# A transformer block kernel on eight cores: the second recurrence gate on the off-diagonal quadrants of TensorE, and bias rows loaded for two partitions and spread by TensorE

## The chip, the cores and the metric

The kernel runs as one program on all 8 cores of one Trainium2 chip. No data passes between the cores: each computes 64 of the 512 tokens and repeats the work that a token needs from the tokens before it. The metric is the device time of the slowest core, in microseconds; the profile is one execution of that core (core 3), measured by the hardware profiler. Cores 0 to 3 lie on one die, cores 4 to 7 on the other.

## The reference

One layer of a hybrid streaming encoder over x of 512 x 1024:

```
xn = rmsnorm(x);  proj = xn @ w_in + b_in          # lru_x, lru_g, q, k, v, g_lru, g_attn
xc = conv(lru_x)                                   # causal, width 4
r, i = sigmoid(xc_blk @ w_rg + b_rg), sigmoid(xc_blk @ w_ig + b_ig)   # 16 blocks of 64 x 64
a = exp(8 * r * log_sigmoid(lru_L)); u = sqrt(1 - a*a) * i * xc
h = scan(a, u);  y_lru = h * gelu(lru_g)
y_attn = sliding-window attention(q, k, v)         # rms-normed heads, rope, window of 128
x1 = x + (sig(g_lru) * (y_lru @ w_o_lru) + sig(g_attn) * (y_attn @ w_o_attn)) @ w_out
y  = x1 + PEER(rmsnorm(x1))   # 8 heads pick 16 of 16384 experts per token; rows of u_emb, v_emb are gathered
```

Everything is float32. The two parts of this case are the block-diagonal gates r and i, and the biases that are added along a row (b_in of kv, q, lru_g, g_lru, g_attn, and the two head gains).

## The kernel before, in words

**Layout.** Each core holds the recurrence's input for up to 512 tokens, channels on partitions: 8 tiles of 128 channels x 512 tokens (`xc`, `rb`, `ib`). Attention, the output projections and PEER are done for the core's own 64 tokens with `folded`: the 64 tokens are the stationary operand and the two halves of 1024 output columns go to partitions 0 to 63 and 64 to 127 of one PSUM bank. All weights stream from HBM as 512 KB slabs in `SLAB_ORDER` through a ring of 17 places; SyncE (SP) issues the loads in that order and waits for a place to come free only.

**Order.** There is no scheduler: each of the five engines has its own hand-written list and they meet at semaphores. TensorE's list is: three matmuls on zeros (L1120), `first_tile`, `lru_tile(1)`, the sum of squares for the rms (L1127), the kv projection (L1114), then alternately `lru_tile(m)` (24 matmuls, L1079 and L1055), `folded` projections (L1101) and `lru_gates(m)` (L1090), with the attention heads' transposes (L1154, L1159), scores (L1168) and the rest between them.

**The gates.** For tile m, `lru_gates` makes four matmuls of 64 x 64 weights by 64 x 512 (`gw`, two gates g, two halves h of the partitions). Gate g goes to bank 2 + g; half h is read from partitions 64h to 64h+63 and written to the same partitions. ScalarE (`gate_sigmoids`, L494, L495) then applies the sigmoid and per-channel bias to each bank, 128 x 512 at a time, and signals `gate_sig`; GpSimd multiplies i by xc (L424), ScalarE and VectorE make a, the root and the scan from it later (`decay`, `square`, `root`, `scan`).

**The front.** `x` arrives in 8 parts of 256 KB (L386, into `ib`). ScalarE rounds each to `x_hi` (L481), VectorE makes the remainder `x_lo` (L666), GpSimd and ScalarE square them (L415, L483), VectorE sums the squares and TensorE's `first_tile` (L1064, L1069) follows part by part. ScalarE's list begins with a table load, one small exp, `upper(0)` (L474, the weights' upper part) and then the eight `x_hi`.

**The bias rows.** `row` is 128 x 2688 words: the kv bias repeated on 128 partitions, four biases with one half on partitions 0 to 63 and the other on 64 to 127, and two gains. It is one load of 1344 KB on SP's list between slabs ("q", 5) and ("lru", 3) (L394), and is first read by VectorE's `add_bias("kv")` (L737) after `conv(1)`. Of the 128 partitions only two contents differ: 0 to 63 are alike, 64 to 127 are alike.

Of the kernel before, what the change touches and what calls it, by code (L numbers as in the profile page):

```python
# [137 lines left out]
def build(nc, x_t, x_own, real, slabs, gates_w, sub_keys, vecs, rows, mats, lates, late_halves,  # L138
          u_emb, v_emb, out):
    with ExitStack() as ctx:  # L140
# [64 lines left out]
        q_t = sb("q_t", [P, 4, P], F32, heads)  # L205
        heads.close()
        turned = ExitStack()
        p_t = sb("p_t", [P, SCORES, P], F32, turned)
# [3 lines left out]
        sb("after_heads", [P, 4 * HALF], F32, mid)  # L212
        sc = sb("sc", [P, SCORES, NEAR], F32, mid)
        head_tmp = sc[:].rearrange("p k t -> p (k t)")[:, 0:HALF]
        rope_tmp = sc[:].rearrange("p k t -> p (k t)")[:, HALF:HALF + 4 * 8 * ROPE_HALF]\
# [49 lines left out]

        STAT, INV_RMS, OUT_BANK = 5, 4, 1

# [7 lines left out]
        x_loaded = [sem(f"x_loaded{k}") for k in range(KB)]  # L276
        vec_loaded, mat_loaded, row_loaded = sem("vec_loaded"), sem("mat_loaded"), sem("row_loaded")
        real_loaded, gw_loaded, h1_loaded = sem("real_loaded"), sem("gw_loaded"), sem("h1_loaded")
        keys_loaded, halves_loaded = sem("keys_loaded"), sem("halves_loaded")
# [83 lines left out]
        @block.sync  # L363
        def _(sp):
            sp.dma_start(vec[:], vecs).then_inc(vec_loaded, 16)
            for i, key in enumerate(SLAB_ORDER):
# [24 lines left out]
                if i == SLAB["lru", 2]:  # L391
                    sp.dma_start(gw[:], gates_w).then_inc(gw_loaded, 16)
                if i == SLAB["q", 5]:
                    sp.dma_start(row[:], rows).then_inc(row_loaded, 16)  # L394
                if i == SLAB["lru", 4]:
# [68 lines left out]
        def _(act):  # L464
            step = Steps(act, act_step)
            a = nc.scalar.activation
            act.wait_ge(lam_e, 1)
            a(lam[:, 1, :], lam[:, 0, :], ACT.Exp).then_inc(lam_e, 1)
            def upper(m):
                act.wait_ge(*loaded(("lru", m)))  # L470
                if m >= 2:

                    act.wait_ge(lru_done, m - 1)
                a(w_hi[:, m % 2, :], place(("lru", m)), ACT.Copy).then_inc(w_hi_ready, 1)  # L474

            upper(0)

            act.wait_ge(vec_loaded, 16)
# [10 lines left out]
            def gate_sigmoids(m):  # L489
                if m >= PLACES:  # L490

                    act.wait_ge(h_ready, m - PLACES + 1)
                act.wait_ge(gate_mm, m + 1)
                a(rb[:, m % PLACES, :], bank[2][:], ACT.Sigmoid, bias=col("b_rg", m))  # L494
                a(ib[:, m, :], bank[3][:], ACT.Sigmoid, bias=col("b_ig", m)).then_inc(gate_sig, 1)  # L495

# [124 lines left out]
        def _(dve):  # L621
# [200 lines left out]
            for m in range(KB):  # L822
# [7 lines left out]
                if m == 1:  # L830
                    dve.wait_ge(row_loaded, 16)
                    add_bias("kv", kv[:], of_near)
# [209 lines left out]
        def _(pe):  # L1042
# [40 lines left out]
            def lru_gates(m):  # L1083
                if m:
                    pe.wait_ge(gate_sig, m)
                pe.wait_ge(gw_loaded, 16)
                pe.wait_ge(conv_ready, m + 1)
                for g, h in ((0, 0), (1, 1), (0, 1), (1, 0)):
                    at = slice(HALF_P * h, HALF_P * (h + 1))
                    last = mm(bank[2 + g][at, :], gw[at, g, m, :], xc[at, m % PLACES, :], start=True, stop=True)  # L1090
                last.then_inc(gate_mm, 1)
# [27 lines left out]
            pe.wait_ge(consts_ready, 1)  # L1119
            for _ in range(3):  # L1120
                mm(bank[7][:], zeros[:, 0:P], zeros, start=True, stop=True)
            first_tile()
            lru_tile(1)
            pe.wait_ge(ss_ready, 1)
            squares = rb[:, PLACES - 1, :]
# [338 lines left out]
```

## Time and profile before

| | |
|---|---|
| three runs, median | 391.4 us (389.26 to 400.26) |
| profiled execution, its own time | 390.52 us |
| its span, core 3, first to last instruction | 388.7 us |
| spans of the 8 cores | 379.2 to 388.7 us |
| busy on core 3 | PE 258.8, VectorE 240.7, GpSimd 175.5, ScalarE 88.4 us |
| DMA | 117.44 MB, 302 GB/s over the span |

The span has two halves. Up to about 168 us the block's dense part runs; from there on GpSimd issues gathers of expert rows and the rest waits for them. Below, "records" are the trace's lines: a float32 matmul leaves two records on PE and two on PEld (the weight load), so "x8" at L1090 is one call of `lru_gates`, and "x16" at L1101 is eight matmuls. A few records can be missing. An instruction's idle time is only worth something where that engine's work is what ends last.

### The profile page before, as it was taken

What the parts mean: (1) busy time and instruction counts of PE and PEld (TensorE: products, weight loads), DVE (VectorE), ACT (ScalarE), POOL (GpSimd) and SP (SyncE); (2) the same over time, 40 slices, a digit from 0 to 9 for tenths busy, and PEclk for the clock granted to TensorE, in tenths of its full rate; (3) what the DMA queues carried; (4) which work ended last, traced back from release to release, by engine and by line L of the source; (5) the groups of instructions that cost most, each with busy time, mean ns of one, the idle gap of its engine ahead of it and who ended that gap; (6) DMA issues with size and microseconds to landing.
All of it is one profiled execution on the core that took longest, in us unless ns stands there. A gap on an engine that the chain in (4) does not pass through costs nothing.

```text
span 388.7 us, 3624 instructions; the slowest of 8 cores (379.2 to 388.7 us)
## 1 busy us (share of the span) xinstructions
PE 258.8 (67%) x1240; PEld 116.8 (30%) x1240; DVE 240.7 (62%) x490; ACT 88.4 (23%) x143; POOL 175.5 (45%) x154
## 2 busy tenths in 40 slices
PE   5799999999989989994364360740924606318176
PEld 1484554565733346783000110100101101001031
DVE  0988958989999932669955517947055082460550
ACT  2803062194877510335110000110000000000000
POOL 1622062316114000058646767567566575775640
PEclk9599999999999878887576585575675975958669
DMA  6999999999469999949999999999999999999991
GB/s 144 352 324 345 333 327 337 336 315 304 185 193 300 336 338 345 319 123 298 340 303 294 304 309 338 315 339 316 309 339 317 330 322 327 335 321 319 312 389 56
DMA packets 32858, 117.44 MB, mean 302 GB/s; under 512 B 3652, under 2 KB 3908, under 8 KB 32584
## 3 DMA queue, kind: packets, MB, share of 16 engines
q0 software_dynamic: 18432, 67.12, 52.6%
q1 hardware_dynamic: 14408, 50.10, 39.2%
q8 instruction: 10, 0.16, 0.2%
q14 instruction: 8, 0.07, 0.1%
HBM read 116.94 MB, written 0.26 MB: 302 GB/s over the span
## 4 chain that ended last, share of the span: by engine, by line
DMA 41%; PE 27%; DVE 13%; issue 11%; POOL 5%; ACT 1%; SPq 0%; POOLq 0%; DVEq 0%; ACTq 0%
DMA ring<-v_emb,expert 9%; DMA rows_early<-u_emb,expert 8%; DMA ring<-u_emb,expert 7%; DMA rows_in<-v_emb,expert 6%; DMA rows_in<-u_emb,expert 6%; PE bank L1079 5%; PE bank L1212 4%; PE bank L1101 4%; DMA rows_early<-v_emb,expert 3%; POOL rows_in L457 3%; DVE xc L706 3%; PE bank L1090 2%; PE bank L1055 2%; POOL ring L457 2%; DMA ib<-x_t 2%
## 5 line engine op out<-in xcount | busy, mean ns | idle before, releaser
L996 DVE CUSTOM_DVE_ANT_0 ring<-ring,x_wide 128x1024 f32<-128x1024 f32 x26 | 31.9, 1226 | 45.8 <-DMA ring<-u_emb,expert 45.2
L1316 PE MATMUL bank<-ring,w_sel 128*64 128x512 f32 x100 | 31.7, 759 | 42.2 <-DVE w_sel L1010 36.3
L408 POOL TENSOR_TENSOR w_lo<-ring,w_hi 128x1024 fp32r<-128x1024 f32 x8 | 20.4, 2545 | 61.8 <-ACT w_hi L474 57.9
L1316 PE MATMUL bank<-rows_early,w_sel 128*64 128x512 f32 x64 | 23.1, 834 | 33.2 <-DVE w_sel L1010 27.6
L457 POOL DMA_INDIRECT rows_in<-u_emb,expert x21 | 19.8, 945 | 53.8 <-DVE expert L973 42.9
L1316 PE MATMUL bank<-rows_in,w_sel 128*64 128x512 f32 x76 | 23.9, 753 | 26.8 <-DVE w_sel L1010 25.6
L596 ACT ACTIVATE acts<-dots 128x8 f32<-128x8 f32 x8 | 1.7, 210 | 169.4 <-DVEq L999 169.4
L996 DVE CUSTOM_DVE_ANT_0 rows_in<-rows_in,x_wide 128x1024 f32<-128x1024 f32 x21 | 25.4, 1232 | 19.1 <-DMA rows_in<-u_emb,expert 18.8
L457 POOL DMA_INDIRECT ring<-u_emb,expert x26 | 24.7, 952 | 18.4 <-issue 5.9
L457 POOL DMA_INDIRECT ring<-v_emb,expert x25 | 28.0, 1118 | 8.0 <-issue 6.8
L1101 PE MATMUL bank<-ring,xg_near 128*64 128x512 f32 x128 | 29.2, 598 | 0.0
L1316 PEld LDWEIGHTS bank<-ring,w_sel 128*64 128x64 f32 x100 | 7.1, 165 | 67.6 <-DVE w_sel L1010 39.8
L457 POOL DMA_INDIRECT rows_in<-v_emb,expert x19 | 21.7, 1141 | 9.4 <-issue 4.9
L706 DVE SCALAR_TENSOR_TENSOR xc<-lru_in,vec,xc 128x512 f32<-128x512 f32 x24 | 22.7, 948 | 0.8
L1079 PE MATMUL bank<-x_hi,w_hi 128*128 128x512 f32 x56 | 22.5, 403 | 0.0
L1079 PE MATMUL bank<-x_lo,w_hi 128*128 128x512 f32 x56 | 21.9, 391 | 0.0
L424 POOL TENSOR_TENSOR ib<-ib,xc 128x512 f32<-128x512 f32 x8 | 12.1, 1507 | 21.8 <-ACT ib L495 21.8
L457 POOL DMA_INDIRECT rows_early<-v_emb,expert x16 | 18.6, 1161 | 6.4 <-issue 5.4
L1316 PEld LDWEIGHTS bank<-rows_early,w_sel 128*64 128x64 f32 x64 | 4.2, 168 | 51.3 <-DVE w_sel L1010 29.5
L1316 PEld LDWEIGHTS bank<-rows_in,w_sel 128*64 128x64 f32 x76 | 4.9, 157 | 44.3 <-DVE w_sel L1010 26.9
L1273 PE MATMUL bank<-ring,after_lower 128*64 128x128 f32 x256 | 18.1, 307 | 0.0
L996 DVE CUSTOM_DVE_ANT_0 rows_early<-rows_early,x_wide 128x1024 f32<-128x1024 f32 x9 | 11.0, 1226 | 10.3 <-DMA rows_early<-u_emb,expert 10.1
(235 smaller groups left out, 502.0 us busy)
## 6 DMA issues: line engine op xcount, KB each, us to landing
ring<-slabs SPq DMA_DIRECT2D x75, 512.0 KB, 17.9
rows_early<-slabs SPq DMA_DIRECT2D x8, 512.0 KB, 10.2
ib<-x_t SPq DMA_DIRECT2D x8, 256.0 KB, 8.2
row<-rows SPq DMA_DIRECT2D x1, 1344.0 KB, 22.2
keys<-sub_keys SPq DMA_DIRECT2D x1, 1024.0 KB, 21.6
gw<-gates_w SPq DMA_DIRECT2D x1, 512.0 KB, 16.2
rows_wide<-slabs SPq DMA_DIRECT2D x1, 512.0 KB, 4.5
ring<-u_emb,expert POOLq DMA_INDIRECT x26, 11.6
```

The lines of the kernel that those rows point to most:

```text
L408: pool.tensor_tensor(w_lo[:, m % 2, :], place(("lru", m)), w_hi[:, m % 2, :].bitcast(F32), ALU.subtract).then_inc(w_lo_ready, 1)
L424: pool.tensor_tensor(ib[:, m, :], ib[:, m, :], xc[:, m % PLACES, :], ALU.mult).then_inc(gated, 1)
L457: pool.indirect_dma_start(rows_of(i), None, (u_emb, v_emb)[table], bass.IndirectOffsetOnAxis(expert[:, r, GROUPS * h2 + g:GROUPS * h2 + g ...
L706: ins = v.scalar_tensor_tensor(out=xc[:, m % PLACES, :], in0=src[:, k:k + T], scalar=w[k], in1=xc[:, m % PLACES, :], op0=ALU.mult, op1=ALU ...
L996: v.tensor_tensor_reduce(slot, slot, x_wide[:], 1.0, 0.0, ALU.mult, ALU.add, dots[:, batch % 2, g:g + 1]).then_inc(dot_done, 1)
L1055: last = mm(bank[m % 2][:], w_lo[:, m % 2, cols_of(k)], x_hi[:, k, :], start=False, stop=(k == KB - 1))
L1079: mm(bank[m % 2][:], w_hi[:, m % 2, cols_of(k)], x_part[:, k, :], start=(k == 0 and x_part is x_hi), stop=False)
L1090: last = mm(bank[2 + g][at, :], gw[at, g, m, :], xc[at, m % PLACES, :], start=True, stop=True)
L1101: last = mm(bank[BANK[name]][OWN * h:OWN * (h + 1), :], x(k), w[:, HALF * h:HALF * (h + 1)], start=(k == 0), stop=(k == KB - 1))
L1212: last = mm(bank[QUARTER_BANK[name][p]][OWN * h:OWN * (h + 1), 0:QUARTER], x(k), w[:, at:at + QUARTER], start=(k == 0), stop=(k == KB - 1))
L1273: last = mm(bank[QUERY_BANK[r % 2][p]][OWN * h:OWN * (h + 1), 0:P], hg_t[:, TURNED[4 * half_k + n], :], w[:, P * (2 * n + h):P * (2 * n + ...
L1316: last = mm(bank[OUT_BANK][OWN * h:OWN * (h + 1), :], w_sel[:, batch % 2, g, :], rows_of(i)[:, HALF * h:HALF * (h + 1)], start=(batch == 0 ...
```

## The change

- The second gate (g = 1, bank 3) writes the other half's partitions: the half on partitions 0 to 63 goes to 64 to 127 and the reverse. The four matmuls of a tile then use R0/C0, R1/C1, R0/C1, R1/C0 in this order (g, h) = (0,0), (0,1), (1,0), (1,1); before, the order was (0,0), (1,1), (0,1), (1,0).
- ScalarE's sigmoid of that gate becomes two activations of 64 x 512, each reading one half of the bank and writing the other half's partitions. The signal is on the second.
- The load of `row` is gone. Two small loads stand first on SP's list, ahead of `vec`: `row_pair`, rows 0 and 64 of the bias matrix (2 x 2688), and `pair_eye` (2 x 128), which has ones for partitions 0 to 63 in its first row and for 64 to 127 in its second.
- TensorE makes one matmul on zeros in place of three, then waits for the two loads and makes six matmuls `pair_eye` by `row_pair` (2 partitions deep, 512 columns, the last 128) into banks 2 to 7.
- ScalarE copies the six banks into `row`: two ahead of `upper(0)`, four between it and the first `x_hi`. TensorE waits for all six before it writes bank 5 again; VectorE's `add_bias("kv")` waits for them in place of the load.

```diff
@@ sync
+            sp.dma_start(row_pair, rows.rearrange("(h t) n -> h t n", h=2)[:, 0, :]).then_inc(row_loaded, 16)
+            sp.dma_start(pair_eye, late_halves[:, EYE:EYE + P]).then_inc(row_loaded, 16)
             sp.dma_start(vec[:], vecs).then_inc(vec_loaded, 16)
...
-                if i == SLAB["q", 5]:
-                    sp.dma_start(row[:], rows).then_inc(row_loaded, 16)
@@ scalar
+            def spread_rows(chunks):
+
+                for c in chunks:
+                    n = min(HALF, N_ROW - HALF * c)
+                    act.wait_ge(row_mm, c + 1)
+                    a(row[:, HALF * c:HALF * c + n], bank[ROW_BANK + c][:, 0:n], ACT.Copy).then_inc(row_spread, 1)
+
...
+            spread_rows(range(2))
             upper(0)
+            spread_rows(range(2, ROW_CHUNKS))
...
-                a(ib[:, m, :], bank[3][:], ACT.Sigmoid, bias=col("b_ig", m)).then_inc(gate_sig, 1)
+                for h in range(2):
+                    at, other = (slice(HALF_P * n, HALF_P * (n + 1)) for n in (h, 1 - h))
+                    last = a(ib[at, m, :], bank[3][other, :], ACT.Sigmoid,
+                             bias=vec[at, VEC["b_ig"] + m:VEC["b_ig"] + m + 1])
+                last.then_inc(gate_sig, 1)
@@ vector
-                    dve.wait_ge(row_loaded, 16)
+                    dve.wait_ge(row_spread, ROW_CHUNKS)
@@ tensor
-                for g, h in ((0, 0), (1, 1), (0, 1), (1, 0)):
-                    at = slice(HALF_P * h, HALF_P * (h + 1))
-                    last = mm(bank[2 + g][at, :], gw[at, g, m, :], xc[at, m % PLACES, :], start=True, stop=True)
+                for g, h in ((0, 0), (0, 1), (1, 0), (1, 1)):
+                    at, to = (slice(HALF_P * n, HALF_P * (n + 1)) for n in (h, (h + g) % 2))
+                    last = mm(bank[2 + g][to, :], gw[at, g, m, :], xc[at, m % PLACES, :], start=True, stop=True)
...
-            for _ in range(3):
-                mm(bank[7][:], zeros[:, 0:P], zeros, start=True, stop=True)
+            mm(bank[7][:], zeros[:, 0:P], zeros, start=True, stop=True)
+            pe.wait_ge(row_loaded, 32)
+            for c in range(ROW_CHUNKS):
+                n = min(HALF, N_ROW - HALF * c)
+                mm(bank[ROW_BANK + c][:, 0:n], pair_eye, row_pair[:, HALF * c:HALF * c + n], start=True, stop=True)\
+                    .then_inc(row_mm, 1)
             first_tile()
             lru_tile(1)
+            pe.wait_ge(row_spread, ROW_CHUNKS)
```

ScalarE's list from its start, before (`lam` is the small exp, `w_hi` is `upper(0)`, `xc` and `rb` hold squares of x):

```order
L468 ACT_TABLE_LOAD
L468 ACTIVATE lam<-lam 128x8
L474 ACTIVATE w_hi<-ring 128x1024
L481 ACTIVATE x_hi<-ib,vec 128x512 x8
L483 ACTIVATE xc<-ib 128x512 x2
```

The same place after the change:

```order
L474 ACT_TABLE_LOAD
L474 ACTIVATE lam<-lam 128x8
L480 ACTIVATE row<-bank 128x512 x2
L487 ACTIVATE w_hi<-ring 128x1024
L480 ACTIVATE row<-bank 128x512 x3
L480 ACTIVATE row<-bank 128x128
L496 ACTIVATE x_hi<-ib,vec 128x512 x8
```

Six copies out of PSUM now stand ahead of the first `x_hi`, two of them ahead of `w_hi` too.

TensorE's list from its start after the change, with what each matmul waits for (before, L1121 stood three times and first_tile followed at once):

```order
L1139 MATMUL bank<-hn 128x512 [waits consts_ready]
L1143 MATMUL bank<-pairs 128x512 [waits row_loaded]
L1143 MATMUL bank<-pairs 128x512 x4
L1143 MATMUL bank<-pairs 128x128
L1083 MATMUL bank<-x_hi,w_hi 128x512 [waits x_hi_ready,w_hi_ready]
```

Two matmuls on zeros are gone, six matmuls from two partitions and one wait for a load have come in front of the first tile.

## Rows read from the trace of the kernel before

**Rows 1.** The chain of work that ended last: start us, us, what.
```profile
9.73 0.73 ACT x_hi L481
...
46.49 1.86 PE bank L1090 x8
48.35 3.58 PE bank L1101 x16
...
75.20 1.43 PE bank L1090 x6
76.90 1.54 PE bank L1168 x28
...
84.14 0.70 DVE lru_in L699
...
137.52 4.61 PE bank L1212 x24
...
168.67 1.11 POOL rows_in L457
```

**Rows 2.** Waits, 15 to 84 us: engine line waited for: us, times, longest.
```profile
ACT rb L494 <- PE bank L1090: 23.6, 4, 13.5
...
DVE lru_in L699 <- PE bank L1055: 4.3, 1, 4.3
...
DVE sc L788 <- PE bank L1168: 0.9, 1, 0.9
```

**Rows 3.** Stretches: us, busy PE, PEld, DVE, ACT, POOL, clock, DMA share, GB/s.
```profile
20.00:40.00 20.00, 20.00 (x84) 12.59 (x84) 16.42 (x31) 3.04 (x4) 5.19 (x2) 0.97 0.99 332
...
100.00:120.00 20.00, 18.34 (x94) 8.93 (x92) 19.20 (x26) 15.46 (x22) 3.03 (x2) 1.00 0.57 175
```

**Rows 4.** Weight loads of one call of lru_gates: start us, us, engine, line.
```profile
46.42 0.20 PEld L1090 LDWEIGHTS bank<-xc,gw 64*64 64x64 f32 x4 [0.35 <-issue]
46.90 0.14 PEld L1090 LDWEIGHTS bank<-xc,gw 64*64 64x64 f32 x2 [0.29 <-issue]
47.33 0.14 PEld L1090 LDWEIGHTS bank<-xc,gw 64*64 64x64 f32 x2 [0.29 <-issue]
```

**Rows 5.** ScalarE from 75 to 78 us: start us, us, engine, line.
```profile
75.73 0.59 ACT L523 ACTIVATE q_t<-bank 128x512 f32<-128x512 f32 x1
77.12 0.69 ACT L494 ACTIVATE rb<-bank,vec 128x512 f32<-128x512 f32 x1 [0.80 <-PE bank L1090]
77.71 0.68 ACT L495 ACTIVATE ib<-bank,vec 128x512 f32<-128x512 f32 x1
```

**Rows 6.** The start on core 3, all engines in order of time.
```profile
1.52 5.49 PE L1121 MATMUL bank<-hn 128*128 128x512 f32 x6 [1.52 <-DVE hn L628]
...
6.99 1.06 ACT L474 ACTIVATE w_hi<-ring 128x1024 fp32r<-128x1024 f32 x1 [3.73 <-DMA ring<-slabs]
...
10.43 5.37 POOL L415 TENSOR_TENSOR xc<-ib 128x512 f32<-128x512 f32 x4
10.49 8.51 DVE L666 SCALAR_TENSOR_TENSOR x_lo<-ib,vec,x_hi 128x512 fp32r<-128x512 f32 x8 [7.48 <-ACT x_hi L481]
...
18.50 2.88 SPq L394 DMA_DIRECT2D row<-rows  x1
```

**Rows 7.** The matmuls on zeros on core 2, whose span is the shortest.
```profile
1.52 4.30 PE L1121 MATMUL bank<-hn 128*128 128x512 f32 x6 [1.52 <-DVE hn L628]
```

**Rows 8.** SP's issue of a load for two partitions: ns min/median/max.
```profile
L375 SPq DMA_DIRECT2D after_lower<-late_halves x1: 311/311/311, 98.8 to 98.8; - x1
```

**Rows 9.** DMA issues: count, KB each, median us from issue to landing.
```profile
row<-rows SPq DMA_DIRECT2D x1, 1344.0 KB, 22.2
...
vec<-vecs SPq DMA_DIRECT2D x1, 65.0 KB, 1.9
```

**Rows 10.** A matmul two partitions deep: ns min/median/max, first and last start.
```profile
L1239 PE MATMUL bank<-rows_wide,after_lower x2: 693/741/789, 129.4 to 130.0; 2*128 2x512 f32 x2
```

**Rows 11.** The first reader of row: ns min/median/max, first and last start.
```profile
L737 DVE SCALAR_TENSOR_TENSOR kv<-bank,tok_rms,row x1: 746/746/746, 45.1 to 45.1; 128x512 f32<-128x512 f32 x1
```

More of the change, by code:

```diff
@@ L206, in build @@
         heads.close()
+        pairing = ExitStack()
+        pairs = sb("pairs", [P, 4 * HALF + SCORES * NEAR], F32, pairing)
+        pairing.close()
         turned = ExitStack()
@@ L213, in build @@
         sc = sb("sc", [P, SCORES, NEAR], F32, mid)
+        row_pair, pair_eye = pairs[0:2, 0:N_ROW], pairs[0:2, N_ROW:N_ROW + P]
         head_tmp = sc[:].rearrange("p k t -> p (k t)")[:, 0:HALF]
@@ L266, in build @@
         STAT, INV_RMS, OUT_BANK = 5, 4, 1
+        ROW_BANK, ROW_CHUNKS = 2, (N_ROW + HALF - 1) // HALF
         early_ready = [sem(f"early_ready{i}") for i in range(len(EARLY))]
@@ L277, in build @@
         vec_loaded, mat_loaded, row_loaded = sem("vec_loaded"), sem("mat_loaded"), sem("row_loaded")
+        row_mm, row_spread = sem("row_mm"), sem("row_spread")
         real_loaded, gw_loaded, h1_loaded = sem("real_loaded"), sem("gw_loaded"), sem("h1_loaded")
```

## The prediction

> **What bounds the kernel now.** I read the chain of waits first, then the waits by stretch, then the engines' rows in time, and last the order lists of both kernels.
>
> The chain [rows 1] has four stretches. Up to about 16 us it is the front: the load of x, the first x_hi on ScalarE at 9.73, then VectorE's x_lo. From there to 84.1 it is TensorE alone, piece after piece, with the gate calls of 1.86 us among them. From 84.1 to 137.5 it is mostly VectorE. Then TensorE projects and PEER chooses; at 168.67 the gathers begin, and from there to the end the chain is nearly all transfers and their issue. The change touches nothing behind 137.5, so what is gained or lost at 137.5 shifts the rest unchanged. Only the first 137 us have to be worked out.
>
> **The gates.** A call takes 1.86 us [rows 1]. Its weight loads [rows 4] show how: four records at once at 46.42, two more at 46.90, two at 47.33. Records come in pairs 0.43 us apart, and eight records make four pairs, 1.72 us, plus about 0.14 us at the seam. So already two gate matmuls run side by side, R0/C0 with R1/C1, and the second pair repeats the same two quarters behind them. After the change all four matmuls have a quarter each. If all four run side by side, two steps of 0.43 and the seam are left: 1.0 us, 0.86 us less per call. Bounds from rows: nothing gained (the pairs stay as they are) and 0.93 (half of 1.86). I take 0.86, since every combination of two that occurs runs at full overlap: different rows and columns [rows 4]; same columns, different rows in the scores, where 28 records of 128 columns take 1.54 us [rows 1], 0.055 us each, while a record of 512 columns that is alone takes 0.43 and a quarter of that, 0.11, would be one at a time; same rows, different columns in L1101, 16 records in 3.58 us [rows 1], 0.22 each, half of the 0.43. No row has four at once.
>
> What of it reaches the end:
> - Calls 0, 1, 2 (the first at 46.49, [rows 1]) lie in TensorE's unbroken stretch: 3 x 0.86 = 2.6 us.
> - Call 3 at 75.20 is followed by the scores, which need ScalarE's q_t, done at 75.73 + 0.59 = 76.32 [rows 5]; the scores begin at 76.90 [rows 1]. At most 76.9 - 76.4 = 0.5 us. So TensorE is 3.1 us ahead at the scores.
> - VectorE has to follow. It waits 4.3 us for tile 3's last matmul (two calls stand ahead of it, so 1.72 us earlier) and then not again until the scores, 0.93 us [rows 2]. So without that last wait it is 1.72 + 0.93 = 2.65 us ahead, less than TensorE's 3.1. **Gain at 84 us: 2.65.**
> - Calls 4 to 7 are bought on TensorE but VectorE sets the pace: it is busy 19.2 of 20 us from 100 to 120 [rows 3]. Worth nothing, unless VectorE had slack: then at most 4 x 0.86.
>
> **The third activation.** The nearest rows are the two gate sigmoids, 77.12 to 77.71 start to start [rows 5]: 0.59 us for 128 x 512. A 64 x 512 one has the same columns per partition. Bounds 0.3 (half) and 0.59; I take 0.59 for each, so i is ready 0.86 - 0.59 = 0.3 us sooner than before where TensorE gates it, and up to 0.59 later where ScalarE does. Behind it on ScalarE stand the next upper(m), the decays and the square roots, and for these VectorE and TensorE wait. ScalarE is idle in each round of the first 84 us (four waits for a gate call, 23.6 us in all, [rows 2]), and from 100 to 120 it is busy 15.5 of 20 [rows 3], with VectorE the later one. I price it at nothing; without that cover it is 0.59 us each time, 8 x 0.59 = 4.7 in all.
>
> **The bias load.** It takes SP 2.88 us at 18.50 [rows 6] and lands 22.2 us later [rows 9], at 40.7, while its first reader comes at 45.1 [rows 11]. Its 1344 KB are 4.1 us at 332 GB/s [rows 3]. Nobody waits for it, and nobody in 15 to 84 us waits for a slab: what VectorE waits for there is TensorE [rows 2]. So: worth nothing; bounds 0 and 4.1.
>
> **The new start.** Here the change costs.
> - SP: two loads for two partitions ahead of vec. Such an issue is 0.31 us [rows 8], with a gap of some 0.06 between issues: 0.7 us later for vec, the first slab and all of x. Their landing isn't shown; the nearest is vec, 1.9 us after issue [rows 9], so both land near 3.2.
> - TensorE: three matmuls on zeros take 5.49 us on core 3 [rows 6], 1.7 each. That is the 1.2 GHz level (4 x 512 columns at 1.2 GHz are 1.71), although the granted clock stands at 1.00 in that stretch; on core 2 they take 4.30 [rows 7], as the last of them ran near the faster level. A matmul two partitions deep is no cheaper: its records begin 0.6 us apart and last 0.7 [rows 10]. So the zeros end at 3.2, chunk 0 at 4.9, chunk 1 at 6.6. If the clock rises near 7 us, the rest at 0.86 end at 9.6; if not, at 12.2.
> - ScalarE: it copies chunk 0 and 1 by 7.3, makes w_hi at 7.0 + 0.7 = 7.7 to 8.7 [rows 6], then the four others at about 0.6 each (the same row class), to 10.8. The first x_hi starts there instead of 9.73 [rows 1]: 1.1 us late. In the cold case it is 12.8, 3.1 us late.
> - From there part is caught up. Before, ScalarE paused for x; now all of x has landed when it comes to it. VectorE's x_lo run at about 1.45 us each while GpSimd squares beside it (5.37 us), and 0.75 each later; eight take 8.51 [rows 6]. GpSimd's squares move to 11.1 to 16.5. From 11.5, three and a half x_lo until 16.5 and the rest at 0.75 end at 19.9 against 19.0. TensorE and the sum of squares follow that.
>
> **Cost of the start: 1.2 us**; bounds 0.7 (SP's shift alone) and 3.1 (cold to the end, nothing caught up).
>
> **Sum against the profiled execution:** 390.5 - 2.65 + 1.2 = 389.1 us. That execution lies 0.9 us below the median of the three runs shown (391.4), so the sum carries that doubt too.
>
> **The rivals.**
> - *Same bank, one after the other.* In the new order (0,0) writes bank 2 from row half R0 and (0,1) writes bank 2 from R1, next to each other; likewise (1,0) and (1,1) in bank 3. Before, neighbours from different row halves always wrote different banks, here and in the scores. If two row halves can't write one bank at a time, then (0,0) runs alone, (0,1) with (1,0), and (1,1) alone: three steps of 0.86 and the seam, 2.7 us, 0.85 more than before. Calls 0 to 3 all lie on TensorE's path: 390.5 + 3.4 + 1.2 = **395.1**; with all four apart (3.6 us a call) 398.6. For it: no row shows two row halves in one bank. Against it: within each column half the two rows' outputs are in different banks here too, as in the scores. It decides the sign as soon as a call takes more than about 1.45 us. The Trainium skill (TensorEngine Tiling (Array Packing), Restrictions and Gotchas) speaks for this rival: row tiles are to write different banks and can't use one bank at the same time. No row of this trace shows such a pair, so the trace neither agrees nor disagrees.
> - *The pairs stay pairs.* Four streams of moving data and four of output might be more than two steps allow, and the call stays at 1.86: 390.5 + 1.2 = **391.7**.
> - *The start costs its upper bound.* The clock stays at 1.2 GHz through all six matmuls, or the two small loads land late: 390.5 - 2.65 + 3.1 = **391.0**. For it: on core 3 the three matmuls on zeros never sped up [rows 6]. Against it: they did on core 2 [rows 7], and ScalarE's pauses for x absorb part.
> - *The traffic taken away counts.* DMA is at 0.99 of its share from 20 to 40 us [rows 3], and 4.1 us less of it could bring everything forward: at most 389.1 - 4.1 = **385.0**. Against it: nobody waits for a slab there.
>
> **How the numbers follow.** Four side by side with the start as summed 0.50; same bank 0.13; pairs stay 0.12; start at its bound 0.17; traffic counts 0.08. The likeliest gives 389.1, by itself 387.5 to 391. The range reaches down to 386.0 and up to 395.3, which takes in the first rival and leaves out most of the last and the case of four apart. Against the profiled time 2% is 7.8 us (about what a measurement of this kernel can tell from no change), so faster means under 382.7 and slower over 398.3: faster 0.02, same 0.94, slower 0.04 (most of it four matmuls apart).
>
> **What would show it.** A call of lru_gates near 1.0 us, with its eight weight loads in two groups, shows the quarters at work; 1.86 the pairs; 2.7 the bank. The first x_hi between 10.3 and 11.5 on core 3, and the last row copy just ahead of it, show the start. The scores' end should come 1.5 to 2 us sooner than 78.44, VectorE's wait at tile 3 should stay near 4 us, and its 0.93 us ahead of the scores' shift should be gone. The gathers should begin near 167.2. Wrong would be: ScalarE late for decays, so that VectorE waits between 84 and 137; or TensorE waiting for the sum of squares at 28 us.

## The result, and the profile after

The changed kernel against the one before, on one chip: **0.9935 times the time, 95% interval 0.9911 to 0.9959**, that is 2.5 us less, against the 1.4 us forecast (389.1 from 390.5). The difference is within the 2% that the prediction took as the limit. In ten of the 19 runs the cores of one die ran slower, which makes the median of all 393.8 where the other nine lie from 386.99 to 389.8, and since the profiled execution is one of the ten, with cores 0 to 3 the slower ones, the rows below are of cores 4 to 7. The kernel before is read on the same cores.

The stretch from 40 to 60 us on the page's core 3 and on core 4 (busy PE, PEld, DVE, ACT, POOL, then granted clock, DMA share, GB/s):

```profile
40.00:60.00 20.00, 20.00 (x82) 10.91 (x79) 14.51 (x31) 7.21 (x9) 4.96 (x3) 0.81 0.99 319
40.00:60.00 20.00, 20.00 (x96) 11.24 (x94) 16.65 (x29) 9.03 (x11) 8.04 (x4) 1.00 1.01 318
```

TensorE never pauses on either, but core 3 gets through 82 matmul records and core 4 through 96. The granted clock is 0.81 on the one and 1.00 on the other, so this difference is not the kernel's. From the profile's page:

```profile
span 392.0 us, 3656 instructions; the slowest of 8 cores (382.1 to 392.0 us)
...
PE 266.8 (68%) x1248; PEld 123.1 (31%) x1248; DVE 238.2 (61%) x490; ACT 98.1 (25%) x157; POOL 177.4 (45%) x154
...
DMA packets 32722, 116.09 MB, mean 296 GB/s; under 512 B 3640, under 2 KB 3898, under 8 KB 32574
```

1.35 MB of 117.44 are gone; ScalarE is 9.7 us busier, for the six copies and eight more activations.

**The start**, core 4, from the list of all engines in order of time (start us, us, engine, line, what):

```profile
0.75 0.35 SPq L371 DMA_DIRECT2D pairs<-rows  x1
...
1.44 0.36 SPq L373 DMA_DIRECT2D vec<-vecs  x1
...
1.52 2.08 PE L1139 MATMUL bank<-hn 128*128 128x512 f32 x2 [1.52 <-DVE hn L647]
...
3.53 9.33 PE L1143 MATMUL bank<-pairs 2*128 2x512 f32 x12
...
7.83 1.05 ACT L487 ACTIVATE w_hi<-ring 128x1024 fp32r<-128x1024 f32 x1
...
11.27 4.48 POOL L421 TENSOR_TENSOR xc<-ib 128x512 f32<-128x512 f32 x4
...
12.46 0.77 ACT L480 ACTIVATE row<-bank 128x512 f32<-128x512 f32 x2 [1.11 <-PE bank L1143]
```

ScalarE's x_hi and VectorE's x_lo after the change, and then x_lo before, all on core 4:

```profile
13.11 5.00 ACT L496 ACTIVATE x_hi<-ib,vec 128x512 fp32r<-128x512 f32 x8
```
```profile
13.87 6.40 DVE L685 SCALAR_TENSOR_TENSOR x_lo<-ib,vec,x_hi 128x512 fp32r<-128x512 f32 x8 [9.59 <-ACT x_hi L496]
```
```profile
10.10 8.39 DVE L666 SCALAR_TENSOR_TENSOR x_lo<-ib,vec,x_hi 128x512 fp32r<-128x512 f32 x8 [7.09 <-ACT x_hi L481]
```

And the chain that ended last on core 4 after the change, up to 29 us (start, us, what):

```profile
3.60 8.84 PE bank L1143 x10
...
12.46 0.45 ACT row L480
...
13.23 0.62 ACT x_hi L496
...
28.63 0.79 PE bank L1151 x8
```

The six matmuls two partitions deep take 9.33 us, and from 4.54 us on their weight loads stand 0.85 us apart up to the last: the 1.2 GHz level all the way. The first x_hi comes at 13.1 on each of the eight cores, against 7.1 to 10.0 before (9.73 on core 3, [rows 1]). This time is on the chain.

**A gate call**, core 4, the weight loads and then TensorE (before: [rows 4] and 1.86 us in [rows 1]):

```profile
46.78 0.21 PEld L1109 LDWEIGHTS bank<-xc,gw 64*64 64x64 f32 x8 [0.35 <-issue]
```
```profile
46.79 1.09 PE L1109 MATMUL bank<-xc,gw 64*64 64x512 f32 x8
47.81 3.65 PE L1120 MATMUL bank<-ring,xg_near 128*64 128x512 f32 x16
```

Eight weight loads in 0.21 us where there were three groups, and the next work begins 1.02 us after the call. ScalarE, which waits for the call's result, starts its sigmoid 1.15 us after the call's start (47.94 us), where before it was 1.99 us (47.34 after 45.35): 0.84 us less by an engine that waits.

**VectorE's waits**, core 4, 15 to 84 us (us in all, times, longest), after:

```profile
DVE lru_in L718 <- PE bank L1074: 2.6, 1, 2.6
DVE lru_in L718 <- ACT inv_rms L502: 0.9, 1, 0.9
```

The 4.3 us at tile 3 [rows 2] are 2.6, and the wait for the scores, 0.9 us, is gone. TensorE ends the scores at 75.8 on this core, 1.6 us sooner than before.

**ScalarE around call 3**, core 4 (before: [rows 5]):

```profile
73.55 0.59 ACT L542 ACTIVATE q_t<-bank 128x512 f32<-128x512 f32 x1
74.11 0.69 ACT L509 ACTIVATE rb<-bank,vec 128x512 f32<-128x512 f32 x1
74.81 1.38 ACT L512 ACTIVATE ib<-bank,vec 64x512 f32<-64x512 f32 x2
76.21 0.72 ACT L519 ACTIVATE xc<-rb,lam 128x512 f32<-128x512 f32 x1
```

From rb's start to ScalarE's next instruction behind the gate it is 2.10 us now.

A few points in time carry the rest. All are means over cores 4 to 7, in us from the span's start: the first matmul of the sum of squares, VectorE's first operation on tile 5, the end of its second y_t (where the chain leaves VectorE), the first gather.

| | squares | tile 5 | 2nd y_t | gather |
|---|---|---|---|---|
| before | 27.2 | 83.2 | 136.5 | 166.5 |
| after | 28.5 | 82.0 | 134.4 | 163.4 |

So the start cost 1.2 on these cores (1.3 as a mean over all eight), the stretch to tile 5 gave 2.5 (56.0 to 53.5 us on each of these cores), and the stretch behind it 0.9 (53.3 to 52.4). At the second y_t the net is 2.2. Between there and the gathers another 0.9 appeared, in work that the change doesn't touch; over all traces of this case this piece varies from 27.2 to 29.7 us as a mean over the eight cores, and it is 27.5 in e2, without the gate half, so I give it no cause.

Within the 2.5 us, counted from the squares on core 4: VectorE starts tile 3 1.70 us sooner, which is two shorter calls. It loses 0.3 up to tile 4, as one of its instructions takes 1.06 us in place of 0.75 (shown below at e4), and gains 1.1 up to tile 5, 0.94 of it the wait for the scores.

### The profile page after: what moved, and what is told of

It reads as the page before. It is cut to its first block, busy times and chain, and to the rows that moved or that the text cites. A ratio compares the mean times of both kernels' runs of the same rounds, so it can differ in the third digit from the quotient of the medians.

```text
span 392.0 us, 3656 instructions; the slowest of 8 cores (382.1 to 392.0 us)
## 1 busy us (share of the span) xinstructions
PE 266.8 (68%) x1248; PEld 123.1 (31%) x1248; DVE 238.2 (61%) x490; ACT 98.1 (25%) x157; POOL 177.4 (45%) x154
## 4 chain that ended last, share of the span: by engine, by line
PE 42%; DMA 32%; issue 10%; POOL 8%; DVE 6%; ACT 1%; DVEq 0%; POOLq 0%
DMA ring<-u_emb,expert 10%; PE bank L1120 9%; PE bank L1098 8%; DMA ring<-v_emb,expert 6%; DMA rows_in<-u_emb,expert 6%; DMA rows_early<-u_emb,expert 4%; PE bank L1074 4%; PE bank L1340 4%; PE bank L1236 3%; DMA rows_early<-v_emb,expert 3%; DMA rows_in<-v_emb,expert 3%; POOL rows_in L463 3%; PE bank L1109 2%; POOL ring L463 2%; PE bank L1143 2%
## 5 line engine op out<-in xcount | busy, mean ns | idle before, releaser
L1340 PE MATMUL bank<-ring,w_sel 128*64 128x512 f32 x100 | 30.7, 742 | 43.9 <-DVE w_sel L1029 38.2
L414 POOL TENSOR_TENSOR w_lo<-ring,w_hi 128x1024 fp32r<-128x1024 f32 x8 | 19.7, 2465 | 70.6 <-ACT w_hi L487 65.4
L1340 PE MATMUL bank<-rows_in,w_sel 128*64 128x512 f32 x76 | 21.8, 696 | 29.0 <-DVE w_sel L1029 26.5
L1015 DVE CUSTOM_DVE_ANT_0 rows_in<-rows_in,x_wide 128x1024 f32<-128x1024 f32 x21 | 25.5, 1226 | 21.4 <-DMA rows_in<-u_emb,expert 20.9
L1120 PE MATMUL bank<-ring,xg_near 128*64 128x512 f32 x128 | 35.3, 703 | 0.0
L463 POOL DMA_INDIRECT ring<-v_emb,expert x25 | 29.0, 1160 | 9.5 <-issue 7.1
L463 POOL DMA_INDIRECT ring<-u_emb,expert x26 | 24.3, 936 | 18.8 <-DMA ring<-v_emb,expert 4.6
L1098 PE MATMUL bank<-x_hi,w_hi 128*128 128x512 f32 x56 | 24.6, 440 | 0.0
L463 POOL DMA_INDIRECT rows_early<-v_emb,expert x16 | 20.7, 1295 | 7.1 <-issue 4.2
L1098 PE MATMUL bank<-x_lo,w_hi 128*128 128x512 f32 x56 | 23.9, 427 | 0.0
L430 POOL TENSOR_TENSOR ib<-ib,xc 128x512 f32<-128x512 f32 x8 | 13.2, 1650 | 20.4 <-ACT ib L512 20.4
L725 DVE SCALAR_TENSOR_TENSOR xc<-lru_in,vec,xc 128x512 f32<-128x512 f32 x24 | 19.8, 826 | 0.8
L1297 PEld LDWEIGHTS bank<-ring,after_lower 128*64 128x64 f32 x256 | 16.6, 156 | 1.6 <-issue 1.1
## 6 DMA issues: line engine op xcount, KB each, us to landing
rows_early<-slabs SPq DMA_DIRECT2D x8, 512.0 KB, 10.3
keys<-sub_keys SPq DMA_DIRECT2D x1, 1024.0 KB, 20.4
```

The source lines that it names most:

```text
L414: pool.tensor_tensor(w_lo[:, m % 2, :], place(("lru", m)), w_hi[:, m % 2, :].bitcast(F32), ALU.subtract).then_inc(w_lo_ready, 1)
L430: pool.tensor_tensor(ib[:, m, :], ib[:, m, :], xc[:, m % PLACES, :], ALU.mult).then_inc(gated, 1)
L463: pool.indirect_dma_start(rows_of(i), None, (u_emb, v_emb)[table], bass.IndirectOffsetOnAxis(expert[:, r, GROUPS * h2 + g:GROUPS * h2 + g ...
L725: ins = v.scalar_tensor_tensor(out=xc[:, m % PLACES, :], in0=src[:, k:k + T], scalar=w[k], in1=xc[:, m % PLACES, :], op0=ALU.mult, op1=ALU ...
L1015: v.tensor_tensor_reduce(slot, slot, x_wide[:], 1.0, 0.0, ALU.mult, ALU.add, dots[:, batch % 2, g:g + 1]).then_inc(dot_done, 1)
L1098: mm(bank[m % 2][:], w_hi[:, m % 2, cols_of(k)], x_part[:, k, :], start=(k == 0 and x_part is x_hi), stop=False)
```

## The experiments

The theory as it stood after the comparison: calls 0 to 3 give what was summed; the start costs what ScalarE's copies delay; traffic is worth nothing. Its rivals: TensorE itself is late at the start, whatever ScalarE does; the traffic counts; the third activation costs something on the path; and the 0.9 behind tile 5 is either the shorter calls 4 to 7 or a different meeting of VectorE with GpSimd. Ratios are against the kernel before on the same chip. Three chips were used: e1 to e4, e5 to e8 and e9 to e12 each shared one. Where stretches are given for "cores at full clock", these are the cores with a granted clock of 1.00 from 40 to 84 us.

### The two halves apart: e1_gates_only, e2_rows_only

e1 is the kernel before with the gates' part of the diff alone; e2 is the change with the gates put back (the matmuls shown here, and the sigmoid as one activation again):

```diff
-                for g, h in ((0, 0), (0, 1), (1, 0), (1, 1)):
-                    at, to = (slice(HALF_P * n, HALF_P * (n + 1)) for n in (h, (h + g) % 2))
-                    last = mm(bank[2 + g][to, :], gw[at, g, m, :], ...)
+                for g, h in ((0, 0), (1, 1), (0, 1), (1, 0)):
+                    at = slice(HALF_P * h, HALF_P * (h + 1))
+                    last = mm(bank[2 + g][at, :], gw[at, g, m, :], ...)
```

> The gate half of the change alone (matmuls on four quarters, three activations); the bias rows are loaded as before. Theory A (the gates gain 2.65 us up to the scores, VectorE collides less often with GpSimd after that, and the new start gives 1.3 us back): the start's milestones stand where they stood before (first x_hi near 7 to 10 us), VectorE's second y_t ends about 3.3 us sooner than before and the time falls by 3.3 to 4.2 us, ratio 0.989 to 0.992, faster than the whole change. Rival B (the traffic taken away is what gained): 0.995 or above. Rival C (the third activation delays VectorE): y_t less than 2 us sooner.

> The bias half alone: two small loads, six matmuls, six copies at the start, gates as before. Theory A: first x_hi at 13.1 us on every core, sum of squares 1.3 us later, second y_t 1.0 to 1.5 us later than before, ratio 1.002 to 1.004. Rival B (less traffic gains): ratio under 0.998.

Measured: e1 0.9951 [0.9919, 0.9983], e2 1.0038 [1.0013, 1.0064]. e1's second y_t lies at 133.0 to 134.0 on cores 4 to 7, some 3.2 us sooner than before, with squares at 27.3 (mean of all cores). e2's squares lie at 28.55, 1.4 us later than before, its first x_hi at 13.1 on every core, and the two later stretches are those of before, 56.0 and 53.3, on the six cores at full clock. By these points the two halves add up: one costs 1.4 to 1.5, the other gives 3.2 to 3.4.

The times say less. e1's fell by 1.9 us and not by 3.3 or more, and 0.9951 is the figure that was named for rival B, the traffic; that e1 beats the whole change (0.9935) wasn't seen either. What speaks against rival B is not e1's time but e2, which moves the same few bytes as the change: its time rose by the 1.5 us that its second y_t is late, so no gain by the traffic shows before or behind that point. Where the rest of e1's 3.2 us went stays open.

### What the start waits for: e3_late_copies, e11_late_again

The whole change, with ScalarE's six copies moved from ahead of the first x_hi to behind its squares of x:

```diff
-            spread_rows(range(2))
             upper(0)
-            spread_rows(range(2, ROW_CHUNKS))
...
+            spread_rows(range(ROW_CHUNKS))
             act.wait_ge(ms_ready, 1)
```

> The whole change, but ScalarE's six copies stand behind its squares of x, where it waits about 9 us for the rms, in place of ahead of x_hi. Theory A' (the start's cost is ScalarE's queue: x_hi waits for the copies, these for matmuls at the 1.2 GHz level): first x_hi back near 8 to 10.5 us, sum of squares at 27.3 to 28 in place of 28.5, time 0.6 to 1.2 us under the whole change. Rival D (TensorE itself is what is late: its row matmuls end at 12.7, and the first tile begins behind them at the slow clock): the sum of squares stays at 28.3 or later and the time equals that of the whole change.

> The whole change with late copies, once more, beside the change itself on one chip. Theory A': 1.0 to 1.5 us under the change (0.3 to 0.4%), ratio to before 0.990 to 0.993. Rival: the same as the change, as TensorE and the gathers take the gain back.

ScalarE of e3 on core 4:

```profile
7.48 1.06 ACT L487 ACTIVATE w_hi<-ring 128x1024 fp32r<-128x1024 f32 x1 [2.94 <-DMA ring<-slabs]
8.45 1.32 ACT L494 ACTIVATE x_hi<-ib,vec 128x512 fp32r<-128x512 f32 x2
...
17.78 2.68 ACT L480 ACTIVATE row<-bank 128x512 f32<-128x512 f32 x6
```

The sum of squares, TensorE on core 4, in e3 and in the change:

```profile
27.10 1.02 PE L1150 MATMUL bank<-ones,rb 128*128 128x1 f32 x8 [0.45 <-DVE rb L696]
```
```profile
28.47 0.95 PE L1151 MATMUL bank<-ones,rb 128*128 128x1 f32 x8
```

TensorE's six matmuls are as they were, ending near 12.9, yet all 1.4 us came back: as a mean over the cores the squares are at 27.1, as before the change. So it was the place of the copies in ScalarE's list that cost, and the six matmuls with the copies out of the way cost nothing in sum.

It did not come back through x_hi alone. Four points of the start, means over the eight cores; the second is where TensorE's records of 512 columns change from 0.43 to 0.23 us apart, that is from the 1.2 to the 2.4 GHz level:

| | first x_hi | 2.4 GHz from (range) | VectorE has summed the squares | TensorE starts on them |
|---|---|---|---|---|
| before | 8.3 | 20.4 (18.5 to 21.5) | 25.9 | 27.1 |
| after | 13.1 | 20.2 (18.5 to 21.8) | 27.9 | 28.5 |
| e3 | 8.9 | 18.8 (17.4 to 22.0) | 26.7 | 27.1 |
| e6 (below) | 10.1 | 20.9 (19.7 to 22.4) | 27.0 | 28.0 |

Before the change the squares were ready 0.3 to 1.8 us before TensorE came to them, so TensorE ended last there on every core. That slack took up part of the delay of x_hi. In e3 TensorE works without a pause from 1.52 to 16 us (in the change it stands still for 1.1 us at 12.9), its faster level comes 1.4 us sooner on average, and on five of the eight cores it now waits for the squares (0.45 us on core 4). What six late matmuls would cost with the faster level at its old time, no run shows.

Times: e3 0.9928 [0.9900, 0.9957]; e11, the same kernel on another chip, 0.9962 [0.9926, 0.9999], outside the 0.990 to 0.993 expected, beside the change itself at 0.9994 (e12, below). The distance of the two, 0.3% or 1.2 us, is what was expected, but their intervals overlap. By its points in time this is the version to keep.

### The clock at the start: e6_deep_rows

The six matmuls read 128 partitions of zeros in place of the two partitions. The biases and gains are left out by this (`row` becomes zero).

```diff
-                mm(bank[ROW_BANK + c][:, 0:n], pair_eye, row_pair[:, HALF * c:HALF * c + n], ...)
+                mm(bank[ROW_BANK + c][:, 0:n], zeros[:, 0:P], zeros[:, 0:n], ...)
```

> The whole change, but the six row matmuls read 128 partitions of zeros in place of two partitions of biases (row becomes zero: the biases and gains that it holds are left out). Same count, same columns, same place. Theory A (matmuls two partitions deep don't raise the clock, deep ones do): the clock rises between 5 and 8 us as it did on four cores of before, the last of the six ends near 9 to 10 us in place of 12.7, the first x_hi starts at 10.5 to 11.5, and the second y_t comes 0.5 to 1 us sooner than in the change. Rival E (the clock stays low in the first 12 us whatever is streamed): first x_hi at 13.1, nothing moves.

TensorE and then ScalarE of e6, core 4:

```profile
3.39 5.86 PE L1143 MATMUL bank<-hn 128*128 128x512 f32 x12
```
```profile
8.29 1.72 ACT L480 ACTIVATE row<-bank 128x512 f32<-128x512 f32 x4
9.88 3.18 ACT L496 ACTIVATE x_hi<-ib,vec 128x512 fp32r<-128x512 f32 x5
```

The same twelve records in 5.86 us in place of 9.33: their spacing falls from 0.85 to 0.43 us at 5.8 us on core 4, and between 5.1 and 7.4 on the eight. The rise that the prediction assumed comes with 128 partitions of zeros and not with two partitions of biases; depth and contents changed together here, so which of them decides isn't separated. The first x_hi comes at 9.88 (9.4 to 10.4 on the eight, sooner than the 10.5 to 11.5 expected). The squares come at 28.0 (mean of all cores), only 0.5 to 0.7 sooner than in the change: TensorE pauses again behind the six, and its faster level returns at 20.9 (the table above). On the two cores at full clock the second y_t comes 0.7 sooner than in the change on this chip (e5). Time 0.9957 [0.9934, 0.9980], beside e5's 0.9973; their intervals overlap.

### The third activation: e4_one_sigmoid

The changed kernel, with the second gate's sigmoid as one activation of 128 x 512. The halves of that gate are thereby swapped in the output.

```diff
-                for h in range(2):
-                    at, other = (slice(HALF_P * n, HALF_P * (n + 1)) for n in (h, 1 - h))
-                    last = a(ib[at, m, :], bank[3][other, :], ACT.Sigmoid, bias=...)
-                last.then_inc(gate_sig, 1)
+                a(ib[:, m, :], bank[3][:], ACT.Sigmoid, bias=col("b_ig", m)).then_inc(gate_sig, 1)
```

> The whole change with the second gate's sigmoid as one activation of 128 x 512 (the two halves of i stay swapped and take the wrong bias; the work is otherwise the same), so 8 activations fewer. Theory A (ScalarE's third activation is hidden): within 0.3 us of the whole change up to the second y_t. Rival C (it costs on the path): each call up to 0.7 us sooner, the second y_t 1 us or more sooner.

ScalarE of e4 around call 3, core 4:

```profile
74.45 0.69 ACT L509 ACTIVATE rb<-bank,vec 128x512 f32<-128x512 f32 x1
75.04 0.68 ACT L510 ACTIVATE ib<-bank,vec 128x512 f32<-128x512 f32 x1
75.61 0.72 ACT L515 ACTIVATE xc<-rb,lam 128x512 f32<-128x512 f32 x1
```

From rb's start to the next work: 1.16 us, against 2.10 with the two halves. The third activation costs ScalarE 0.94 per call and not 0.59, since each of the three starts 0.70 after the one ahead of it where two full ones stand 0.58 apart. At the second y_t e4 is 0.7 us ahead of the change, between what the two theories said: squares to tile 5 takes 53.1 (53.5 in the change), tile 5 to the second y_t 52.1 (52.4).

But none of this 0.7 is a wait for ScalarE. VectorE starts tile 3 at the same distance from the squares in both, and from there to the second y_t it waits as long in e4 as in the change; its instructions are shorter, by 0.42 us up to tile 5 and by 0.26 behind it (core 4). One of them in the change and in e4, each with GpSimd's multiply beside it, core 4:

```profile
58.91 1.06 DVE L720 SCALAR_TENSOR_TENSOR lru_in<-real_t,vec,lru_in 128x512 f32<-128x512 f32 x1
```
```profile
58.15 1.27 POOL L430 TENSOR_TENSOR ib<-ib,xc 128x512 f32<-128x512 f32 x1
```
```profile
59.26 0.75 DVE L716 SCALAR_TENSOR_TENSOR lru_in<-real_t,vec,lru_in 128x512 f32<-128x512 f32 x1
```
```profile
57.90 1.28 POOL L430 TENSOR_TENSOR ib<-ib,xc 128x512 f32<-128x512 f32 x1
```

In the change the multiply, which needs the gate's i, still runs when VectorE's instruction starts; in e4 it ended at 59.18. The third activation reaches the path by shifting GpSimd against VectorE, which the experiments behind tile 5 take up.

The time, 0.9882 [0.9833, 0.9931] from six runs, is the lowest of all; the difference to e3 (0.9928) lies within the intervals.

### The traffic: e7_no_traffic

The gates' half alone, with the 1344 KB load left out (GpSimd zeroes `row`, so biases and gains are left out):

```diff
-                if i == SLAB["q", 5]:
-                    sp.dma_start(row[:], rows).then_inc(row_loaded, 16)
...
+            pool.memset(row[:], 0.0).then_inc(row_loaded, 1)
```

> The gate half alone, with the bias load of 1344 KB left out altogether (GpSimd writes zeros to row at the start; the biases and gains in it are left out). Theory A (nobody waited for that traffic): same milestones and the same time as the gate half alone, within 0.3%. Rival B (the traffic counts): 1 us or more under the gate half alone.

On the two cores at full clock its stretches are the change's to a tenth, 53.5 and 52.35, and the squares lie at 27.2 (27.3 in e1). So the traffic is worth nothing up to 137 us. Its time is 0.9911 [0.9883, 0.9940], 0.4% under e1's 0.9951 where at most 0.3% was expected. The two are from different chips and their intervals overlap, so this pair can't tell whether fewer bytes help behind 137 us; e2 speaks against it.

### Behind tile 5: e8_mixed, e9_before_small, e10_after_small

e8 is e3 with the four quarters for tiles 0 to 3 only, and for 4 to 7 the order of before, with one activation for each gate:

```diff
+CROSSED = 4
...
-                for g, h in ((0, 0), (0, 1), (1, 0), (1, 1)):
+                for g, h in ((0, 0), (0, 1), (1, 0), (1, 1)) if m < CROSSED else ((0, 0), (1, 1), (0, 1), (1, 0)):
...
```

e9 and e10 are the kernel before and the changed one, with GpSimd's five multiplies behind 100 us one column wide (their products are left out):

```diff
-                pool.tensor_tensor(ib[:, m, :], ib[:, m, :], xc[:, m % PLACES, :], ALU.mult)
+                w = T if m < 5 else 1
+                pool.tensor_tensor(ib[:, m, 0:w], ib[:, m, 0:w], xc[:, m % PLACES, 0:w], ALU.mult)
...
```

> A version meant to beat both: late copies, the four quarters for tiles 0 to 3 only, where TensorE sets the pace, and the old two quarters with two activations for tiles 4 to 7, where VectorE does. Theory A (past tile 3 the shorter call is worth nothing and the third activation costs a little through ScalarE): second y_t 0.3 to 1 us sooner than in the late-copies run (133.1), ratio to before 0.987 to 0.992. Rival F (the shorter calls of tiles 4 to 7 do carry part of the gain, by fewer overlaps of VectorE with GpSimd): second y_t later than 133.1.

> The kernel before, with GpSimd's five multiplies behind 100 us (i times xc of tiles 5 to 7, and the two after the root) made one column wide in place of 512: that part of the recurrence's input is left out. Theory G (VectorE's instructions take 0.9 to 1 us longer each time one of these multiplies starts beside them, and the changed kernel has one such overlap fewer): the stretch from conv(5)'s start to the end of the second y_t falls from 53.3 to about 48.6 us. Rival H (VectorE's slow instructions have another cause, a semaphore or ScalarE): it stays at 52 or more.

> The changed kernel with the same five multiplies made one column wide. Theory G: the stretch from conv(5) to the second y_t is the same as in the kernel before with narrow multiplies, within 0.4 us (0.35 of the difference lies in one earlier overlap that stays), where with the wide ones it was 0.95 us shorter (52.35 against 53.3). Rival H: the 0.95 us stay.

e8: tile 5 to the second y_t takes 52.8 us on cores 0 to 3, between the change (52.35) and before (53.3), and the second y_t comes at 133.4 on the two cores at full clock, later than the 133.1 of e3: rival F held and theory A failed. Its time is 0.9922 [0.9893, 0.9950]. So about half of the 0.95 comes with calls 4 to 7 as changed, and the rest without them.

What the 0.95 consists of shows on VectorE and GpSimd of core 4. Before:

```profile
119.35 1.67 DVE L718 SCALAR_TENSOR_TENSOR xc<-hn,xc 128x512 f32<-128x512 f32 x1
120.95 0.74 DVE L737 SCALAR_TENSOR_TENSOR sg_attn<-bank,tok_rms,row 128x512 f32<-128x512 f32 x1
...
121.80 1.70 DVE L730 TENSOR_TENSOR ib<-ib,xc 128x512 f32<-128x512 f32 x1
123.53 2.18 DVE L731 TENSOR_TENSOR_SCAN ib<-rb,ib 128x512 f32<-128x512 f32 x1
```
```profile
119.21 1.27 POOL L424 TENSOR_TENSOR ib<-ib,xc 128x512 f32<-128x512 f32 x1 [4.87 <-ACT ib L495]
121.67 2.95 POOL L429 TENSOR_TENSOR ib<-ib,xc 128x512 f32<-128x512 f32 x2 [1.20 <-ACT xc L505]
```

After the change:

```profile
117.21 1.57 DVE L736 TENSOR_TENSOR hn<-rb 128x512 f32<-128x512 f32 x1
118.82 0.69 DVE L737 SCALAR_TENSOR_TENSOR xc<-hn,xc 128x512 f32<-128x512 f32 x1
119.43 0.74 DVE L756 SCALAR_TENSOR_TENSOR sg_attn<-bank,tok_rms,row 128x512 f32<-128x512 f32 x1
120.09 0.59 DVE L744 TENSOR_TENSOR rb<-rb,carried 128x7 f32<-128x7 f32 x1
120.72 1.71 DVE L749 TENSOR_TENSOR ib<-ib,xc 128x512 f32<-128x512 f32 x1
122.46 1.22 DVE L750 TENSOR_TENSOR_SCAN ib<-rb,ib 128x512 f32<-128x512 f32 x1
```
```profile
116.82 1.42 POOL L430 TENSOR_TENSOR ib<-ib,xc 128x512 f32<-128x512 f32 x1 [1.78 <-ACT ib L512]
119.29 2.60 POOL L435 TENSOR_TENSOR ib<-ib,xc 128x512 f32<-128x512 f32 x2 [1.05 <-ACT xc L524]
```

Instructions of VectorE that take 0.69 (the scan 1.22) take 0.9 to 1.0 us more where they start while a multiply of GpSimd runs. Before, three are hit in full, 2.95 us; after, it is 0.88 + 0.43 + 1.02 = 2.33, since the second of the three multiplies falls on `sg_attn` and a short instruction. The rest is the `stats` instruction near 91 us, 1.70 us before and 1.35 after. Added over the whole stretch, what VectorE's instructions take above the shortest that the same instruction takes in before, the change, e9 and e10 is 8.35 us before and 7.41 after, and its idle time is the same: that is the 0.95.

With the multiplies narrow, before falls from 53.3 to 49.15 and the change from 52.35 to 49.3 (core 1) to 50.4 (cores 0, 2 and 3): the lead is gone. Rival H falls in both runs, but of theory G's "the same within 0.4 us" only core 1 holds; on the others the lead is turned round by 1.25 us. (Two runs of e9, 387.4 and 387.75 us, and one of e10, 386.3, give no ratio of times; before is 390.7 on that chip.) Where it turned, VectorE waits for TensorE, core 0 of e10 and of e9:

```profile
119.13 0.75 DVE L757 SCALAR_TENSOR_TENSOR sg_attn<-bank,tok_rms,row 128x512 f32<-128x512 f32 x1 [2.15 <-PE bank L1121]
```
```profile
119.38 0.75 DVE L738 SCALAR_TENSOR_TENSOR sg_attn<-bank,tok_rms,row 128x512 f32<-128x512 f32 x1 [0.52 <-PE bank L1102]
```

TensorE had held its last gate call for ScalarE's `ib`, 2.3 us in e10 and not at all in e9. So the 0.95 is a lucky meeting and no gain of the shorter calls as such. That it is the third activation which makes `ib` late in e10, and would come onto the path with a faster VectorE, is likely but not shown: no run has narrow multiplies with one sigmoid.

### The change again: e5_after_again, e12_after_third

The change itself, unaltered, on two of these chips.

> The changed kernel itself, beside the three others of this batch on one chip. Its time against before should be 0.993 to 0.996, first x_hi at 13.1 us, second y_t near 134.3 us on undisturbed cores.

> The change itself, as the partner of the run above: ratio to before 0.994 to 0.997, the sum of squares near 28.5 us against 27.1.

Measured: 0.9973 [0.9947, 0.9998] and 0.9994 [0.9960, 1.0029], both above what was expected, against 0.9935 [0.9911, 0.9959] in the first comparison. The last can't be told from no gain at all. The points in time are the same on cores at full clock (13.1 for the first x_hi, 28.5 for the squares, 53.5, 52.35). But on these two chips several cores had a granted clock of 0.88 to 0.96 from 40 to 60 us, and on those at 0.93 and below squares to tile 5 takes 55 to 59 us. Such a clock comes without the packed gates too: e9, with the gates of before, has cores at 0.89 to 0.98 and takes up to 61 us there, and e2 has two at 0.95. How far it accounts for the smaller gain in time is open.

## Why the prediction was right or wrong

- **Four side by side, 1.0 us a call: right.** 1.02 us, with the eight weight loads in one group (two were forecast). The rival of one bank falls: (0,0) and (0,1) write bank 2 from the two row halves, and the call would have been 2.7 us. The Trainium skill (TensorEngine Tiling (Array Packing), Restrictions and Gotchas) says that different row tiles can't use one bank at the same time. This case's trace doesn't agree for two that write different partitions of it, with 1.02 us a call; two that write the same partitions no run here shows.
- **Gain at 84 us, 2.65: measured 2.5, by the steps forecast.** Tile 3 starts 1.70 sooner (1.72 forecast) and the scores' 0.94 is gone; what is missing comes from the 0.3 us lost between tile 3 and tile 4, where GpSimd's multiply has moved onto an instruction of VectorE, which the working didn't have. The line "should stay near 4 us" in what would show it contradicted the working, by which 4.3 less 1.72 are left, and is wrong: 2.6.
- **The start, 1.2 us: measured 1.2 to 1.4, by another way, and so by luck.** The step that failed is "if the clock rises near 7 us, the rest at 0.86 end at 9.6". It never rose; the matmuls ended at 12.9 and the first x_hi came at 13.1, outside the 10.3 to 11.5 named. (Where it did rise, in e6, the six ended at 9.25.) That is the mechanism of the rival "the start costs its upper bound", but not its 3.1 us. The catching up was undersized: with all of x in place, x_lo took 6.40 us in place of 8.39 on core 4 and ended at 20.3, 1.8 later than before, and the squares 1.4 later. The working also let TensorE follow VectorE at the squares, where before TensorE itself was the later one by 0.3 to 1.8 us. Two errors met in one right sum.
- **Behind tile 5, worth nothing: wrong by 0.95.** VectorE did set the pace, as the row for 100 to 120 us said, and it never waited there. What the step left out is that moving ScalarE and TensorE also moves GpSimd's multiplies against VectorE's instructions; e8 has half of it with calls 4 to 7 as they were.
- **The third activation, 0.59 and hidden: mis-sized.** 0.94 per call. Hidden it is, as VectorE waits no longer for it, but by the shift of GpSimd it is 0.7 us at the second y_t (e4). Without it the gain there would have been 2.9 and not 2.2.
- **Traffic, SP's shift: right.** Nothing in 15 to 137 us (e7). SP's `vec` is issued at 1.44, 0.7 later, as summed.
- **What it comes to.** Forecast net -1.45 at 137 us, measured -2.2 there and -2.5 in time. The 0.75 between -1.45 and -2.2 is 0.95 that wasn't priced, less 0.15 on the calls and 0.05 on the start. "Gathers near 167.2" meant 1.5 sooner; on cores 4 to 7 they came 3.1 sooner, 2.2 of it by the second y_t. That the sum lay so near rests on these terms meeting, and in the two further comparisons (e5, e12) the same kernel gained only 1.1 and 0.2 us.

## What to carry to other kernels

Matmuls of 64 x 64 can run four at a time if each has its own quarter, even two into one bank when they write different partitions; what the crossed halves then cost elsewhere (here a third activation, 0.94 us a tile on ScalarE) has to be in the same sum. Work put in front of a kernel costs by the engine whose list it delays: six copies moved behind the first critical instructions of their own engine gave the whole start back. A gain or a loss without a changed wait may be nothing but two engines meeting differently: compare the durations of the same instructions, and narrow the other engine's work once before counting on it.

## What the runs showed of the hardware

- Matmuls two partitions deep, twelve records back to back over 9.3 us, left TensorE at 1.2 GHz on all eight cores; the same twelve on 128 partitions of zeros came to 2.4 GHz at 5.1 to 7.4 us. Whether depth or contents decide isn't separated.
- The granted clock in the profile's rows can't be relied on in the first 20 us: it reads 1.00 in the first microseconds of before, and after the change up to 20 us on core 4, although the records are 0.85 us apart (0.43 for x_hi by w_hi) as at 1.2 GHz. Before the change it reads 0.50 from 10 to 18 us, with the same 0.43. The spacing of records of one shape is the safer reading.
- A 64 x 512 activation from one half of the partitions to the other takes 0.70 us start to start, more than one of 128 x 512 behind another (0.58). Whether the crossing or the half height does it isn't separated.
- VectorE's 128 x 512 instructions take 0.9 to 1.0 us longer when they start during a GpSimd multiply, but `sg_attn`, one of whose wide inputs is in PSUM, keeps its 0.74. The Trainium skill (SBUF — State Buffer, Who interferes with whom) says that a VectorE instruction with two SBUF inputs contends with a GpSimd one that reads SBUF, and that one with a single SBUF input doesn't, outside VectorE's 2-port modes; these rows agree.
